# Compression of the NSA keys and values with the token blocks as stationary operand

## What was changed

`blk` gets 32 columns for each place (two of them zero) and becomes the stationary operand; the 128x128 slice of w1 streams. The place l goes to the column group l % 4, 32 columns wide, so that four partial sums of 32x128 stand on the four quarters of the partitions of one bank. ScalarE copies them to `h1`, and one product with h1 stationary and a 0/1 matrix of 30 columns (row p has a one in column p % 32) adds the four and turns them to 128x30. The sigmoid and the multiply read that. The products of the other projections now come after the 16 of a chunk instead of between them. In the branch for crowded experts some semaphores are shared.

```diff
-        blk = E(2, CMP_LEN, GROUPS * NCMP)
+        blk = E(2, CMP_LEN, BL)
+        h1 = E(2, P)
...
                 for l in range(16):
-                    last = mm(PB[4 + v][:, 0:GROUPS * NCMP], ring[:, n % RING, l * P:(l + 1) * P], blk[:, v, 16 * (i % 2) + l, :], i % 2 == 0 and l == 0, i % 2 == 1 and l == 15)
-                    if l == 15:
-                        last.then_inc(s["proj_done"], 1)
-                    if i < 2:
-                        t, k = l // KT, l % KT
-                        last = mm(PB[V_AT[i] % 2][:, t * SLOT:(t + 1) * SLOT], hT[:, k, t * P:(t + 1) * P], rw(V_AT[i] % RING)[:, k, :], k == 0, k == KT - 1)
-                        if l == 15:
-                            last.then_inc(s["proj_done"], 1)
-                    else:
-                        fill(delta_goal + (i - 2) * PRODUCTS + l + 1)
+                    c = slice(l % 4 * BL, (l % 4 + 1) * BL)
+                    last = mm(PB[4 + v][c, 0:P], blk[:, v, 16 * (i % 2) + l, :], ring[:, n % RING, l * P:(l + 1) * P], i % 2 == 0 and l < 4, i % 2 == 1 and l >= 12)
+                last.then_inc(s["proj_done"], 1)
+                if i >= 2:
+                    fill(delta_goal + (i - 1) * PRODUCTS)
+                    return
+                for l in range(16):
+                    t, k = l // KT, l % KT
+                    last = mm(PB[V_AT[i] % 2][:, t * SLOT:(t + 1) * SLOT], hT[:, k, t * P:(t + 1) * P], rw(V_AT[i] % RING)[:, k, :], k == 0, k == KT - 1)
+                last.then_inc(s["proj_done"], 1)
+
+            def fold(v):
+                pe.wait_ge(s["h1_ok"], v + 1)
+                mm(PB[4 + v][:, SEQ:SEQ + GROUPS * NCMP], h1[:, v, :], C[:, K_SEL:K_SEL + GROUPS * NCMP]).then_inc(s["sel_mm"], 1)
...
             compress(1)
             for r in range(2, 4):
                 rotate(r)
+            fold(0)
             compress(2)
             for r in range(4, 6):
                 rotate(r)
             compress(3)
+            fold(1)
             fill(w1_goal)
...
-                    fn(s1g[:, 0, :], PB[4][:, 0:GROUPS * NCMP], ACT.Sigmoid).then_inc(s["proj_taken"], 1)
+                    fn(h1[:, 0, :], PB[4][:, 0:P]).then_inc(s["h1_ok"], 1)
+                    act.drain().then_inc(s["proj_taken"], 1)
...
+            act.wait_ge(s["sel_mm"], 1)
+            fn(s1g[:, 0, :], PB[4][:, SEQ:SEQ + GROUPS * NCMP], ACT.Sigmoid).then_inc(s["s1g_ok"], 1)
...
-            fn(s1g[:, 1, :], PB[5][:, 0:GROUPS * NCMP], ACT.Sigmoid).then_inc(s["proj_taken"], 1)
+            fn(h1[:, 1, :], PB[5][:, 0:P]).then_inc(s["h1_ok"], 1)
+            act.drain().then_inc(s["proj_taken"], 1)
+            act.wait_ge(s["sel_mm"], 2)
+            fn(s1g[:, 1, :], PB[5][:, SEQ:SEQ + GROUPS * NCMP], ACT.Sigmoid).then_inc(s["s1g_ok"], 1)
...
+            dve.memset(blk[:, :, :, GROUPS * NCMP:], 0.0)
...
-                dve.wait_ge(s["proj_taken"], W1_AT[2 * v + 1] + 3)
-                tt(s1[:, v, :], s1g[:, v, :], PB[4 + v][:, 0:GROUPS * NCMP], ALU.mult).then_inc(s["w1_act"], 1)
+                dve.wait_ge(s["s1g_ok"], v + 1)
+                tt(s1[:, v, :], s1g[:, v, :], PB[4 + v][:, SEQ:SEQ + GROUPS * NCMP], ALU.mult).then_inc(s["w1_act"], 1)
```

More of the change, by code:

```diff
@@ L309, in build @@
         u_mm u_ok w_ok s_mm s_ok ws_mm vn_ok o_mm sqo_ok so_mm lno_ok oa_ok
-        blk_ok w1_act w2_mm w2_ok qcopy rope_mm rope_ok
+        blk_ok h1_ok sel_mm s1g_ok w1_act w2_mm w2_ok qcopy rope_mm rope_ok
         sc_mm sc_read mx_ok ex_ok pn_ok tp_mm tp_taken cs_mm cs_max cs_exp cs_ok ct_mm ct_ok pv_mm pv_ok
@@ L315, in build @@
         bsel_ok fin_acc fin_ok
-        x_w x_sel x_gat x_xg x_pgt x_gu x_taken x_g x_s x_h x_ht x_hto x_y x_yo x_scat x_done""".split()
+        x_w x_sel x_gat x_xg x_pgt x_gu x_y x_done""".split()
         s = {n: sem(n) for n in names}
@@ L1010, in _ @@
                         last.then_inc(s["x_gu"], 1)
-                        pe.wait_ge(s["x_h"], n + 1)
-                        turn_h().then_inc(s["x_ht"], 1)
-                        pe.wait_ge(s["x_hto"], n + 1)
+                        pe.wait_ge(s["h_ok"], NE + n + 1)
+                        turn_h().then_inc(s["ht_mm"], 1)
+                        pe.wait_ge(s["ht_ok"], NE + n + 1)
                         dn_bias(e)
@@ L1017, in _ @@
                         last.then_inc(s["x_y"], 1)
-                        pe.wait_ge(s["x_yo"], n + 1)
-                        scatter_mm(e, s["x_scat"])
+                        pe.wait_ge(s["y_ok"], NE + n + 1)
+                        scatter_mm(e, s["scat"])
         @block.scalar
@@ L1298, in _ @@
                         n = 2 * i + e
[L1299 to L1302, removed]
+                        act.wait_ge(s["act_g"], NE + n + 1)
+                        gate_sigmoid().then_inc(s["act_s"], 1)
+                        act.wait_ge(s["ht_mm"], NE + n + 1)
+                        take_h().then_inc(s["ht_ok"], 1)
                         act.wait_ge(s["x_y"], n + 1)
-                        take_y().then_inc(s["x_yo"], 1)
+                        take_y().then_inc(s["y_ok"], 1)
             act.preload_act_table_set("natural_log_exp_and_others")
@@ L1746, in _ @@
                             dve.wait_ge(s["x_gu"], n + 1)
-                            ts(gg, PB[0], LIMIT, ALU.min).then_inc(s["x_g"], 1)
+                            ts(gg, PB[0], LIMIT, ALU.min).then_inc(s["act_g"], 1)
                             ts(uu, PB[1], LIMIT, ALU.min, -LIMIT, ALU.max)
@@ L1751, in _ @@
                             dr()
-                            dve.wait_ge(s["x_s"], n + 1)
-                            tt(hh, uu, sg, ALU.mult).then_inc(s["x_h"], 1)
+                            dve.wait_ge(s["act_s"], NE + n + 1)
+                            tt(hh, uu, sg, ALU.mult).then_inc(s["h_ok"], 1)
                             for k in range(TT):
-                                dve.wait_ge(s["x_scat"], 2 * n + k + 1)
+                                dve.wait_ge(s["scat"], 2 * (NE + n) + k + 1)
                                 last = tt(X[:, k, :], X[:, k, :], psum[:, (4 + 2 * k) * 512:(6 + 2 * k) * 512], ALU.add)
```

## The computation

```python
NSA_GROUPS, NSA_DK, CMP_LEN, CMP_STRIDE = 2, 128, 32, 16
n_cmp = (seq - CMP_LEN) // CMP_STRIDE + 1            # 15
cmp_idx = jnp.arange(n_cmp)[:, None] * CMP_STRIDE + jnp.arange(CMP_LEN)[None, :]

def compress(a, pe, w1, w2):                         # w1: (32 * 128, 128)
    blk = a[:, cmp_idx] + pe[:, None, :]
    blk = jnp.moveaxis(blk, 3, 2).reshape(bsz, n_cmp, NSA_GROUPS, -1)
    return jax.nn.silu(blk @ w1) @ w2

kc = compress(k_cmp, pe_k, w1_k, w2_k)
vc = compress(v_cmp, pe_v, w1_v, w2_v)
```

## The kernel as it stood

| | us |
|---|---|
| median of 3 runs | 1509.43 |
| the profiled execution, its own time | 1510.97 |
| its span in the trace | 1509.2 |
| TensorE busy | 1400.6 (93%) |
| weight loads of TensorE busy | 783.2 (52%) |
| VectorE busy | 430.0 (28%) |
| ScalarE busy | 212.3 (14%) |
| GpSimd busy | 69.7 (5%) |

### Its profile

One profiled execution on the slowest core, in us unless ns is written; L12 is line 12 of the kernel. 1 busy time (PEld: TensorE's weight loads), 2 busy tenths in 40 slices (PEclk: granted clock), 3 DMA queues, 4 the chain that ended last, 5 costly groups with the idle time before them and its releaser, 6 DMA issues.

```text
span 1509.2 us, 16742 instructions
## 1 busy us (share of the span) xinstructions
PE 1400.6 (93%) x7104; PEld 783.2 (52%) x7104; DVE 430.0 (28%) x857; ACT 212.3 (14%) x439; POOL 69.7 (5%) x69
## 2 busy tenths in 40 slices
PE   7999999999789999999999998998998988989986
PEld 6887978887678875433433333332332332333322
DVE  3554750232532223131322211221212122122213
ACT  3114212211331120000000000000000000000001
POOL 1212100003400000000000000000000000000000
PEclk9999999999999999999999999999999999999999
DMA  7353342345215908999999999999999999999994
GB/s 246 112 163 92 111 128 94 112 146 161 66 56 188 396 18 342 429 429 428 427 429 430 429 429 428 429 429 429 429 429 427 429 429 427 429 430 429 429 429 176
DMA packets 91884, 470.53 MB, mean 312 GB/s; under 512 B 8187, under 2 KB 63828, under 8 KB 67236
## 3 DMA queue, kind: packets, MB, share of 16 engines
q1 hardware_dynamic: 88500, 468.02, 76.2%
q0 software_dynamic: 656, 1.27, 0.3%
q10 hardware_dynamic: 2656, 0.19, 0.1%
HBM read 468.39 MB, written 1.05 MB: 311 GB/s over the span
## 4 chain that ended last, share of the span: by engine, by line
PE 56%; DMA 34%; DVE 6%; ACT 2%; issue 1%; DVEq 0%; ACTq 0%; SPq 0%
PE psum L472 55%; DMA early<-in_w_gate_up 20%; DMA ring<-in_w_gate_up 8%; DMA early<-in_w_down 5%; DVE early L1316 2%; PE psum L476 2%; DVE mb L1441 1%; DMA spare<-in_w_in 1%; ACT big L1025 1%; DVE small L1541 1%; ACT early L1025 0%; DMA early<-in_mem 0%; DVE early L1322 0%; DVE small L1319 0%; ACT stat L1025 0%
## 5 line engine op out<-in xcount | busy, mean ns | idle before, releaser
L472 PE MATMUL psum<-early,big 128*64 128x512 f32 (+1 forms) x2096 | 467.4, 590 | 39.6 <-DMA early<-in_w_down 19.8
L472 PEld LDWEIGHTS psum<-early,big 128*64 128x64 f32 (+1 forms) x2096 | 146.1, 138 | 323.8 <-issue 242.7
L472 PE MATMUL psum<-spare,ring 128*128 128x256 f32 x1088 | 257.5, 391 | 7.5 <-ACT early L1025 6.5
L472 PEld LDWEIGHTS psum<-spare,ring 128*128 128x128 f32 x1088 | 206.9, 195 | 38.4 <-ACT early L1025 7.0
L472 PE MATMUL psum<-ring,big 128*64 128x512 f32 (+1 forms) x864 | 194.7, 548 | 14.9 <-DMA ring<-in_w_gate_up 9.2
L1319 DVE TENSOR_SCALAR big<-psum 128x512 f32<-128x512 f32 x64 | 41.2, 686 | 479.5 <-PE psum L472 479.5
L1025 ACT ACTIVATE big<-psum 128x512 f32<-128x512 f32 x108 | 62.6, 596 | 774.9 <-PE psum L472 404.6
L1316 DVE TENSOR_TENSOR X<-X,psum 128x1024 f32<-128x1024 f32 (+1 forms) x72 | 80.8, 1159 | 235.8 <-PE psum L472 235.8
L472 PEld LDWEIGHTS psum<-ring,big 128*64 128x64 f32 (+1 forms) x864 | 81.8, 148 | 112.3 <-issue 77.7
L472 PE MATMUL psum<-big 128*128 128x128 f32 (+1 forms) x768 | 128.1, 395 | 1.4 <-ACT big L1025 1.4
L472 PEld LDWEIGHTS psum<-big 128*128 128x128 f32 (+1 forms) x768 | 83.7, 193 | 54.1 <-issue 52.5
(11 more groups left out here) (166 smaller groups left out, 715.9 us busy)
## 6 DMA issues: line engine op xcount, KB each, us to landing
early<-in_w_gate_up SPq DMA_DIRECT2D x86, 2048.0 KB, 38.8
early<-in_w_down SPq DMA_DIRECT2D x43, 2048.0 KB, 40.2
ring<-in_w_gate_up SPq DMA_DIRECT2D x32, 2048.0 KB, 39.1
ring<-in_w_in SPq DMA_DIRECT2D x34, 1024.0 KB, 5.0
spare<-in_w_down SPq DMA_DIRECT2D x11, 2048.0 KB, 39.1
ring<-in_w_down SPq DMA_DIRECT2D x10, 2048.0 KB, 40.2
spare<-in_w_gate_up SPq DMA_DIRECT2D x10, 2048.0 KB, 37.4
ring<-in_xattn_w_kv SPq DMA_DIRECT2D x4, 1024.0 KB, 5.2
```

Source lines behind the costliest of these rows:

```text
L472: return pe.matmul(out, lhsT, rhs, start=start, stop=stop)
```

## On the chip

Run time went down by 0.68%.

The changed kernel takes 1499.58 us (median of 6 runs, 1497.75 to 1501.37) against 1508.51 us for the kernel before (6 runs, 1504.84 to 1509.47): ratio 0.9932, 95% interval 0.9918 to 0.9946, so faster by 0.7%.

The account below looks back on a forecast made before the run. The prediction took TensorE alone to set the time where the change acts. About 7.4 us saved, against two folds at 0.5 us together and draining about 0.5 us, was summed to about 7 us less: 1502.0 us, range 1497.5 to 1508.5.

Parts of the forecast that it names:

- the direction and the path: Whole kernel: faster by over 0.2% with chance 0.77; TensorE alone sets the time where the change acts.
- serial products would win next to nothing: Compression products on TensorE: loading 32 columns and streaming 128, run serially, costs 0.215 us against 0.225 us before.
- The price of a compression product before, 0.225 us, set by loading 128 columns: Old compression products on TensorE: loading 128 stationary columns sets their time, 0.225 us each, 14.4 us for 64.
- about two products would be side by side, near 0.11 us each and 7 us for 64: Compression products in different column groups: about two overlap, since one product's two passes stay in order; saves about 7.4 us.
- a full overlap of four: Compression products: if all four column groups overlap, 64 products take 3.5 us; not counted on.
- The sum itself: Whole kernel: savings of about 7.4 us with the added TensorE work, given as about 7 us less, 1502.0 us.
- The fold at 0.5 us and draining at 0.5 us: Added on TensorE: two folding products, 0.5 us together, and draining where the shape changes eight times, about 0.5 us.
- copies, sigmoid and weights stay off the path: Compression stage: copies lie behind 16 other products, sigmoid and multiply behind four more; weights carry some risk of short wait.
- the gain reaches the end: After compression: later stages follow TensorE and the expert-weight stream starts after them, so the gain should reach the end.

## Afterwards

### Why the prediction was right: the direction and the path held, one term was mis-sized

**The main cause.** The compression products now run in four column groups at the same time. Sixteen took 1.01 us in the changed kernel, 1.47 us when neighbours alternated between two groups, 2.36 us when four neighbours in a row shared a group, and 3.59 us when all went to one group. The kernel followed: 0.9932, 0.9951, 0.9973 and 0.9998 of the time before, and the stage from the first compression product to the product with w2 took 40.1, 42.0, 45.6 and 50.8 us (49.9 us before). In the last of these, with swapped operands, loads of 32 columns, grouped products and fold in place, the whole gain is gone.

**That serial products would win next to nothing** (0.215 us against 0.225 us for one): right. One group measured 0.224 us a product, ratio 0.9998 (0.9985 to 1.0012).

**The price of a compression product before, 0.225 us, set by loading 128 columns:** right in size. Put in a row, with nothing between them, they cost 0.229 us each, and the weight loads were then busy all the time (3.60 of 3.60 us). The streamed columns don't set the price: passes of 30 columns started every 0.112 us there, and so did the passes of 15 columns behind the product with w2, which load 128 columns too.

**That about two products would be side by side, near 0.11 us each and 7 us for 64: this term was mis-sized.** The prediction reasoned that the two passes of one product stay in order in their group and so hold back what follows. They stay in order (one group starts a pass every 0.109 us), but the other groups don't wait for them: four passes start within 20 ns, and four more, within 45 ns, about 0.11 us later. A product cost 0.063 us and 64 of them 4.0 us, 3 us less than predicted and near the 3.5 us that the prediction gave for a full overlap of four. The products became 10.3 us cheaper, not 7.4, and with about 0.5 us for the folds the stage 9.8 us shorter, not 7. The Trainium skill, "TensorEngine Tiling (Array Packing)", section "Key Properties", says that different tiles can load weights and multiply in parallel; the 1.01 us against 3.59 us agree, a factor of 3.6 from four groups.

**The sum itself:** it has a slip. 7.4 us saved less 1.0 us added is 6.4 us, not about 7, and 1502.0 us lies a full 7.4 us below the 1509.43 us it starts from. The predicted time stands 2.4 us above the measured 1499.58 us, inside the range of 1497.5 to 1508.5 us; by its own terms it would have been 1503.0 us, 3.4 us above. That it came closer is luck.

**The fold at 0.5 us and draining at 0.5 us:** right in size. The folds held the next product back by 0.34 us and 0.14 us (341.62 to 341.76). The draining is already part of the 1.01 us for 16 products: eight rounds of 0.109 us are 0.87 us, which leaves 0.14 us a chunk and 0.56 us for four, so the 0.5 us is not to be added a second time.

**That copies, sigmoid and weights stay off the path, and that the gain reaches the end:** right. The chain of waits runs over TensorE alone for 48.64 us from the first of these products; the product with w2 came 10.2 us earlier, the experts 11.3 us and a copy of ScalarE near the end 9.9 us.

**What the sum didn't have:** the clock. In the profiled executions a stretch at half clock after the compression was shorter than before and brought about 1 us, and one near the end cost 1.3 us. Both stood in the two executions of the changed kernel that were profiled; the kernel before was profiled once, and what brings the second stretch about stays open.

### What to carry to other kernels

With its 30 columns streamed against 128 stationary ones, a product here cost 0.22 to 0.23 us, mixed or in a row; with the 30 columns made stationary, in column groups of 32 and grouped by 16, it cost a bit over a quarter of that, 0.063 us. Both halves are needed: in one group the swap won nothing, and single narrow products between wide ones made the kernel 1.4% slower than not swapping at all, since going from wide to narrow and back costs 0.32 us. Let neighbours take different groups, and collect narrow products into runs. Before grouping products that stream few columns, look at the granted clock: the old products with their 30 streamed columns, grouped, made the kernel 0.6% slower (1518.52 us).

### What the runs showed of the hardware that was not expected

- A column group can run ahead of matmuls of another group that stand before it in the program. With four products (eight passes) in a row in one group, a pass started 5 ns behind the first group's fifth, where one group alone never started two closer than 0.108 us; so it was the second group's first. It came 0.44 us behind the first group's first pass, so it didn't run ahead without limit; how far it can was not measured.
- With single products over 32 columns between products over all 128, the change there and back cost 0.32 us in a pair of 0.97 us: 0.20 us behind the wide product and 0.12 us behind the narrow one. The Trainium skill, "TensorEngine Tiling (Array Packing)", section "Key Properties", says that changing the tiling mode drains TensorE, and the idle stretches of the weight loads at each change, 0.33 us and 0.20 us, agree.
- TensorE can be busy without a gap and still lose its clock: in the old products, grouped, 3.6 us of back-to-back passes over 30 streamed columns were followed by a granted clock of 0.52 in the next 3.4 us. With 128 streamed columns in one column group, 3.59 us back to back in the same place, it stayed at 1.00. It doesn't happen each time: 32 passes over 15 streamed columns ended at half clock in the kernel before and at 1.00 in the changed kernel.
